# Redoing the beginning of a fused Griffin/mLSTM layer step: modulation products in fp32, norm and first FFN tiles by pairs of row blocks

**Profiler page.** How to read it: one execution, slowest core, us unless ns; L and a number is a source line. 1 busy time by engine, 2 the same in 40 slices (tenths; PEclk the granted TensorE clock), 3 DMA queues, 4 the chain that set the end, 5 groups by cost and what they waited for, 6 DMA issues and landing times.

```text
span 1508.5 us, 29360 instructions
## 1 busy us (share of the span) xinstructions
PE 1439.2 (95%) x11964; PEld 1405.0 (93%) x11964; DVE 728.6 (48%) x1195; ACT 579.2 (38%) x792; POOL 53.0 (4%) x113
## 2 busy tenths in 40 slices
PE   5699999999999898999999999999989999999996
PEld 4599999999999898999989989899979999999996
DVE  4644544544333466757365747754553333333333
ACT  5544444444222256653334345322242323232221
POOL 1000000000000100000011111100000000000000
PEclk8799999999999899999999999999989999999998
DMA  7355554555433421232234434342312232323321
GB/s 250 119 171 163 168 167 153 163 162 167 123 91 87 143 71 57 70 117 85 74 115 142 144 123 152 118 117 85 98 57 92 89 97 83 97 80 92 90 87 56
DMA packets 49586, 173.99 MB, mean 115 GB/s; under 512 B 6608, under 2 KB 6672, under 8 KB 49136
## 3 DMA queue, kind: packets, MB, share of 16 engines
q1 hardware_dynamic: 43200, 151.68, 32.8%
q0 software_dynamic: 6032, 19.25, 3.7%
q10 hardware_dynamic: 288, 2.13, 0.4%
HBM read 161.28 MB, written 11.75 MB: 115 GB/s over the span
## 4 chain that ended last, share of the span: by engine, by line
PE 87%; DVE 6%; DMA 2%; ACT 2%; issue 1%; SPq 0%; DVEq 0%; ACTq 0%
PE big L500 78%; DMA raw<-w_ada 2%; PE bank L518 2%; PE bank L672 2%; DVE w_l L1031 1%; PE bank L664 1%; DVE tb L1081 1%; PE bank L678 1%; DVE xn_l L1102 1%; PE bank L632 1%; ACT w_h L740 1%; PE bank L542 1%; PE bank L696 1%; PE bank L651 0%; PE bank L537 0%
## 5 line engine op out<-in xcount | busy, mean ns | idle before, releaser
L1031 DVE TENSOR_TENSOR w_l<-raw,w_h 128x1024 fp32r<-128x1024 f32 (+2 forms) x289 | 342.4, 1189 | 391.2 <-ACT w_h L740 388.6
L500 PE MATMUL big<-xn_h,w_h 128*128 128x260 f32 x2320 | 476.8, 287 | 15.9 <-DVE xn_l L1102 10.8
L500 PE MATMUL big<-xn_h,w_l 128*128 128x260 f32 x2320 | 470.0, 284 | 0.0
L500 PE MATMUL big<-xn_l,w_h 128*128 128x260 f32 x2320 | 469.1, 284 | 0.0
L740 ACT ACTIVATE w_h<-raw 128x1024 fp32r<-128x1024 f32 (+2 forms) x289 | 294.3, 1022 | 266.9 <-PE big L500 246.3
L500 PEld LDWEIGHTS big<-xn_h,w_h 128*128 128x128 f32 x2320 | 361.6, 190 | 21.2 <-issue 14.9
L500 PEld LDWEIGHTS big<-xn_l,w_h 128*128 128x128 f32 x2320 | 360.4, 190 | 0.0
L500 PEld LDWEIGHTS big<-xn_h,w_l 128*128 128x128 f32 x2320 | 360.2, 190 | 0.0
L500 PE MATMUL big<-hid_h,w_h 128*128 128x260 f32 x704 | 142.4, 283 | 0.0
L500 PE MATMUL big<-hid_h,w_l 128*128 128x260 f32 x704 | 141.7, 283 | 0.0
L500 PE MATMUL big<-hid_l,w_h 128*128 128x260 f32 x704 | 141.6, 283 | 0.0
(11 more groups left out here) (259 smaller groups left out, 1297.6 us busy)
## 6 DMA issues: line engine op xcount, KB each, us to landing
raw<-ff_in SPq DMA_DIRECT2D x88, 512.0 KB, 3.6
raw<-w_mix SPq DMA_DIRECT2D x81, 512.0 KB, 3.6
raw<-w_ada SPq DMA_DIRECT2D x72, 512.0 KB, 4.0
raw<-ff_out SPq DMA_DIRECT2D x32, 512.0 KB, 3.5
cst_c<-st_C POOLq DMA_DIRECT2D x32, 256.0 KB, 4.4
o_Cs<-cst_c POOLq DMA_DIRECT2D x32, 256.0 KB, 3.3
raw<-ff_out SPq DMA_DIRECT2D x16, 384.0 KB, 3.2
x<-xT ACTq DMA_DIRECT2D x2, 1040.0 KB, 7.4
```

The costliest lines, as they stand in the source:

```text
L500: ins = nc.tensor.matmul(out[:, hf, 0:HALF], a[:, w], b[:, k0 + i, hf * HALF:(hf + 1) * HALF], start=first and i == 0 and s == 0, stop=las ...
L1031: V.tensor_tensor(w_l[c % RING][:, from_:width], raw[:, c % RING, from_:width], w_h[c % RING][:, from_:width], ALU.subtract).then_inc(w_lo ...
```

**Old kernel.**

- median of 3 runs: 1511.03 us (1509.14 to 1512.82)
- profiled execution, whole: 1510.29 us
- its span from first to last instruction: 1508.5 us
- PE busy, matmuls: 1439.2 us (95%)
- DVE busy: 728.6 us (48%)
- ACT busy: 579.2 us (38%)
- mean granted TensorE clock: 0.976

**Computes.**

```
mod  = silu(c) @ w_ada + b_ada                       # 9 vectors of 1024 for the prompt and each of 8 samples
sh1, sc1, ga1, sh2, sc2, ga2, sh3, sc3, ga3 = mod
xn   = rms(x) * g1 * (1 + sc1) + sh1                 # rms over the 1024 features of a token
x    = x + 0.5 * ga1 * ((silu(xn @ w_g) * (xn @ w_u)) @ w_ff1_out)
...                                                  # mixer, second FFN, final norm
```

**Change tried.** The 17 first chunks no longer pass the ring: each has its own place in a buffer `adaw`, which lies where the FFN's hidden values come later, and SP issues all their DMAs at the start, without a wait, with the first two FFN chunks behind the eighth. They are not split; PE multiplies them in plain fp32. The stationary operand is `cs32`, silu(c) in 32 columns (9 used, the rest zero), so that the result fills partitions 0 to 31, one column quarter of the array. One PSUM bank (`B_ROWS`) takes all the groups in turn. The order of w_ada is changed on the host: scale and shift of each row block stand next to each other, so that a group of four chunks gives the modulation of two row blocks. The squares come before everything else on ACT and DVE, and the sums, the root and the spread stand among the first groups. The norm runs in four pairs of row blocks, each behind its group, and the first two FFN tiles (t = 0 and 1) take the products of a pair as soon as it is there. The first turn of the loop is therefore `PPMMPMPMM`, with its two first P already done, and it is written out on all four engines.

```diff
+UP1_TURN0 = "PPMMPMPMM"
-C_FFI1 = ADA_FIRST
+C_FFI1 = 0
+ADA_ORDER = [n for kt in range(KT) for n in (SC1 * KT + kt, SH1 * KT + kt)] + list(range(2 * KT, NMOD * KT))
 # SP
             for c in range(ADA_FIRST):
-                if c == RING:
+                if c == 4:
                     sp_.dma_start(badat[:, :], b_ada).then_inc(small_in, 16)
                     sp_.dma_start(vec[:, :, :], vecs).then_inc(small_in, 16)
-                load(c, c, w_ada[c])
+                elif c == 8:
+                    for n in range(2):
+                        load(C_FFI1 + n, C_FFI1 + n, ff1_in[n])
+                sp_.dma_start(adaw[:, c, :], w_ada[c]).then_inc(ada_in[c], 16)
 # PE
+            def first_rows(c):
+                g, n = divmod(c, 4)
+                if n == 0 and g:
+                    pe.wait_ge(rows_taken, g)
+                pe.wait_ge(ada_in[c], 16)
+                for kt in range(KT):
+                    ins = nc.tensor.matmul(bank[B_ROWS][0:32, n * P:(n + 1) * P], cs32[:, kt, :],
+                                           adaw[:, c, kt * P:(kt + 1) * P], start=kt == 0, stop=kt == KT - 1)
+                ins.then_inc(ada_done, 1)
+            def first_products(g):
+                for t in range(2):
+                    pe.wait_ge(w_lo_ready, C_FFI1 + t + 1)
...
+                    for kt in (2 * g, 2 * g + 1):
+                        pe.wait_ge(lo_ready, S_XN1 + 3 * g + 2 + kt % 2)
...
+            for c in range(0, 4): first_rows(c)
+            first_sums()
+            for c in range(4, 6): first_rows(c)
+            first_spread()
+            first_back(0)
+            for c in range(6, 10): first_rows(c)
+            first_back(1)
+            first_products(0)
+            for c in range(10, 12): first_rows(c)
+            first_products(1)
+            for c in range(12, 14): first_rows(c)
+            first_back(2)
+            for c in range(14, 16): first_rows(c)
+            first_products(2)
+            first_back(3)
+            first_rows(16)
+            first_products(3)
+            first_back(4)
 # ACT, after the squares
+            first_take(0)
+            A(rroot[:, :], bank[B_SUMS][:, 0:CH + 1], ACT.Sqrt, bias=eps_t[:, :], scale=1.0 / D).then_inc(root_taken, 1)
+            first_high(0)
+            first_take(1)
+            split(C_FFI1, C_FFI1, arrivals(C_FFI1))
+            split(C_FFI1 + 1, C_FFI1 + 1, arrivals(C_FFI1 + 1))
+            first_high(1); first_take(2); first_high(2); first_take(3); first_high(3); first_take(4)
 # DVE, after the squares
+            V.reciprocal(rroot[:, :], rroot[:, :]).then_inc(root_ready, 1)
+            first_mods(0); first_norm(0); first_mods(1)
+            split(C_FFI1, C_FFI1)
+            split(C_FFI1 + 1, C_FFI1 + 1)
+            first_norm(1); first_mods(2); first_norm(2); first_mods(3); first_norm(3); first_mods(4)
```

More of the change, by code:

```diff
@@ L315, in build @@
         sel0 = sem("sel0")
-        x_in = sem("x_in")
+        x_in = [sem(f"x_in{i}") for i in range(2)]
         small_in = sem("small_in")
@@ L383, in load_ffn @@
                         src = w_i[i * n_p + before] if kind == "P" else w_ada[i * n_m + (ADA_FIRST + before)]
-                        load(base + k, i * len(pattern) + (base + k), src)
+                        if k >= k0:
+                            load(base + k, i * len(pattern) + (base + k), src)
+                first = 1 if base == C_FFI1 else 0
+                if first:
+                    turn(0, UP1_TURN0, 2)
+                with sp_.Fori(first, loops) as i:
+                    turn(i, pattern, 0)
                 base += loops * len(pattern)
@@ new lines, in first_back @@
+            def first_back(g):
+                if g == len(ADA_GROUPS) - 1:
+                    wait_taken(pe, B_ROWS)
+                else:
+                    pe.wait_ge(rows_taken, g + 1)
+                if g:
+                    pe.wait_ge(mods_ready, g)
+                for n in range(ADA_GROUPS[g][1]):
+                    ins = nc.tensor.transpose(bank[B_BACK][:, n * 32:(n + 1) * 32], arow[0:32, g % 2, n * P:(n + 1) * P],
+                                              ident[0:32, 0:32])
+                ins.then_inc(back_done, 1)
@@ L573, in turn @@
                             product(c, i * len(pattern) + c, t, i * (n_p // 2) + t // 2, xn_h, xn_l, 0, KT,
-                                    ready=xn_split if k == 0 else None)
+                                    ready=xn_split if k == 0 and not first else None)
                             n += 1
@@ L842, in _ @@
             act.wait_ge(cs_ready, 1)
+            act.wait_ge(cs_zero, 1)
+            A(cs32[:, :, 0:NB + 1], cs[:, :, :], ACT.Copy).then_inc(cs32_ready, 1)
             A(cs_hl[:, :, 0:NB + 1], cs[:, :, :], ACT.Copy).then_inc(cs_ready, 1)
[L844 to L851, removed]
-                        take_rows(M_ADA0 + ADA_JOBS.index(("rows", g)), first + n, tb[g % 2], n, max(0, g - 1))
@@ L853, in _, with first_take @@
-            act.wait_ge(const_ready, 7)
-            norm(0, M_NORM1, SH1, S_XN1)
+            for kt in range(KT):
+                if kt % (KT // 2) == 0:
+                    act.wait_ge(x_in[kt // (KT // 2)], 16)
+                squares(kt, kt)
+            def first_take(g):
+                first, n = ADA_GROUPS[g]
+                act.wait_ge(ada_done, first + n)
+                if g >= 2:
+                    act.wait_ge(back_done, g - 1)
+                A(arow[0:32, g % 2, 0:n * P], bank[B_ROWS][0:32, 0:n * P], ACT.Copy
+                  ).then_inc(rows_taken if g + 1 < len(ADA_GROUPS) else taken[B_ROWS], 1)
@@ new lines, in first_high @@
+            def first_high(g):
+                pair = slice(2 * g, 2 * g + 2)
+                act.wait_ge(src_ready, g + 1)
+                A(xn_h[:, pair, NP_:T], ys[:, pair, :], ACT.Copy).then_inc(hi_ready, 1)
+                for kt in (2 * g, 2 * g + 1):
+                    if kt < KT - 1:
+                        act.wait_ge(nrm_ready, kt + 1)
+                    else:
+                        wait_taken(act, B_RSTD)
+                    A(xn_h[:, kt, 0:NP_], tb[kt % 4][:, 0:NP_], ACT.Identity,
+                      bias=mod[:, 2 * kt + 1, 0:1]).then_inc(hi_ready, 1)
@@ L1160, in ffn @@
                 if first:
-                    turn(0)
+                    turn(0, UP1_TURN0)
                 with dve.Fori(first, loops) as i:
```

183 lines of the change are left out of this document (136 added, 47 removed).

**After the run.** The kernel now needs 0.9% less time.

| | before | changed |
|---|---|---|
| median | 1510.76 us, 4 runs (1509.14 to 1512.82) | 1497.28 us, 4 runs (1496.47 to 1497.99) |
| ratio to before | | 0.991, 95% interval 0.9893 to 0.9927 |
| profiled execution: span | 1508.5 us | 1494.9 us |
| PE busy | 1439.2 us (95%) | 1442.6 us (97%) |
| ACT busy | 579.2 us | 548.9 us |

13.5 us were won, where 11.5 had been forecast (1499.5 us; it is 1497.3). PE does more work than before and waits less. A second set of runs of the changed kernel, beside the experiments, gave 1496.67 us and a ratio of 0.9911 (0.9897 to 0.9924).

What follows compares the result with a forecast made beforehand. PE, 95% busy, bounds the kernel except at the beginning, held by loads waiting for splits. PE's summed steps put the second turn at 84.5 instead of 96.0 us, 11.5 us earlier: 1499.5 us against the median, range 1495 to 1508 us (0.79).

Steps and rivals of the forecast that it cites:

- the mark: Start of the first FFN loop's second turn (its first product): forecast at 84.5 us instead of 96.00 us.
- Landing: Loads of the first chunks: 1.25 us each with a full queue, PE starting at 10.65 us and waiting for none later.
- Price of a chunk: PE's fp32 modulation products: 1.75 us a chunk at full clock, instead of 0.96 us for 16 products of 18 columns.
- Clock: First chunks on PE: 5 us at half clock from rest before full clock, costing 2.5 us.
- Sums, spread, transposes: PE's norm work among the chunks: sums 1.3 us, spread 1.1 us, each group's four transposes 0.45 us.
- Waits: PE's waits in the first turn for ACT's row copy and DVE's splits and pairs: 7.9 us together.
- FFN products of a pair: 24 products on PE for each pair of row blocks, at 0.12 us each: 2.9 us.
- Rest of the first turn: PE's P, M, P, M, M up to the second turn: 2 x 5.8 + 3 x 0.96 = 14.5 us.
- Changes of shape: Thirteen changes on PE between fp32 chunks and other work: between 0 and 13 x 0.1 us, upper end taken.
- a time won before it is won one to one: From the second turn on the code is the same, so 11.5 us earlier there meant 11.5 us less in all.
- The clock did rise on fp32 products in 32 columns: Rival at the first chunks: such products don't raise the clock; +20 us, 1518.5 to 1519.5 us; chance 0.07.
- Better than that: Rival on DVE's order: shorter waits, without any of the 7.9 us 1491.6 us; chance of under 1495 us 0.05.

Runs made afterwards that it cites:

- the run with cheap products: Changed kernel with both operands of the first chunks' fp32 products read as bf16 upper halves, 8 one-pass products a chunk; 1493.00 us (one run).
- the run with the early clock: Changed kernel with 13 unused fp32 products of the identity on PE ahead of the first chunk; 1494.23 us (one run).

**Why the prediction was right, step by step.**

The forecast for the mark was 84.5 us, it is 81.80 (83.05 in the second profile). The steps stood in the order that the chain has; their sizes:

- *Landing*: as forecast. PE waits for the first chunk alone; 409 GB/s is 1.28 us a chunk. The first product came at 10.13 us, not 10.65.
- *Price of a chunk*: 1.75 us forecast; the records of a chunk lie 0.109 us apart at full clock, 16 of them are 1.75 us: as forecast. The 1.80 of the chain (3.61 for two) holds part of a change of shape.
- *Clock*: 5 us at half clock forecast, 2.9 measured; 8.54 against 7.15 us with full clock is 1.4 us instead of 2.5. This is no constant: over seven runs with fp32 products first the clock rose 2.8 to 5.5 us behind the first one. The forecast took a value near the upper end of what was to be drawn; which one a run draws is luck.
- *Sums, spread, transposes*: 1.3 + 1.55 forecast, 1.21 + 1.57 measured; the later transposes 1.5 forecast, 1.3 measured.
- *Waits*: forecast 0.8, 1.6, 0.45, 2.2, 1.6 and 1.2 (the 0.25 and the 0.95), together 7.9; measured 0.66, 1.53, none, 1.66, 1.47, 0.86, together 6.2. The pair on DVE was priced a little high from the earlier trace rows: the fourth pair's first row block is there at 59.16 us, 3.1 us behind the pair's start at 56.03, where 3.6 had been taken.
- *FFN products of a pair*: 2.9 forecast; 24 products 0.12 us apart are 2.9. The 3.06 to 3.13 of the chain hold part of a change of shape.
- *Rest of the first turn*: 14.5 forecast, 81.80 - 66.85 = 14.95 measured: a P behind a wait takes 6.02 us, and the second turn waits once more for a split.
- *Changes of shape*: 1.3 us taken, some 1.8 us measured. Two of them in PE's timeline, from FFN products to a chunk and from a chunk to FFN products:

```profile
37.43 0.40 PE L623 MATMUL big<-xn_l,w_h 128*128 128x260 f32 x2
37.67 0.40 PE L623 MATMUL big<-xn_h,w_l 128*128 128x260 f32 x2
38.00 0.62 PE L577 MATMUL bank<-adaw,cs 128*32 128x128 f32 x4
...
40.97 0.71 PE L577 MATMUL bank<-adaw,cs 128*32 128x128 f32 x5
41.61 0.51 PE L623 MATMUL big<-xn_h,w_h 128*128 128x260 f32 x2
41.95 0.40 PE L623 MATMUL big<-xn_l,w_h 128*128 128x260 f32 x2
```

Two FFN products take 0.24 us (37.43 to 37.67), but the two ahead of the chunk 0.33 (37.67 to 38.00). Five records of a chunk take 0.55 us, but 0.64 (40.97 to 41.61) ahead of the FFN products, of which the first two then take 0.34 instead of 0.24. So a change costs 0.1 us into a chunk and 0.2 us into FFN products. In the chain the 17 chunks (the first four taken at full clock, 7.15 us) take 1.0 us more than 17 x 1.75, and the four groups of FFN products 0.8 us more than 4 x 2.9; a small part of this stands behind waits. The run with all FFN products in one piece bears it out: 11.71 us instead of 12.40. From a chunk to the spread (23.42 us), both in plain fp32, the distance is 0.20 us instead of 0.11, so the number type alone is not the reason. The Trainium skill, TensorEngine Tiling (Array Packing), Key Properties, says that a change of tiling mode drains TensorE. The trace agrees in that each of these places shows a distance; that a drain is what fills it, no run shows.

These differences are -0.5 (landing) - 1.1 (clock) - 0.3 (sums, transposes) - 1.7 (waits) + 0.5 (rest of the turn) + 0.5 (changes) = -2.6 us; 81.80 - 84.5 is -2.7.

One sentence of the prediction was wrong: that the code behind the mark is the same and a time won before it is won one to one. The turns in the loop became 0.16 us shorter (above), half of it for a reason that stands in the diff: waits that the first turn alone needs are no longer in the loop. And the second norm, far behind, ran at another clock. Windows over its sums, of before, then changed (columns of the earlier trace rows):

```profile
517.40:518.70 1.30, 1.28 (x10) 1.19 (x10) 0.09 (x1) 0.52 (x1) 1.30 (x3) 1.00 0.94 391
```

```profile
501.70:504.00 2.30, 2.25 (x10) 2.21 (x10) 0.14 (x1) 0.56 (x1) 2.30 (x5) 0.50 0.99 415
```

In the changed kernel's profile the clock stays at half for 13.7 us there, in before for 10.2 us, and from the start of the second norm's sums to the start of the last norm's it takes 1480.66 - 501.75 = 978.9 us instead of 1495.11 - 517.40 = 977.7. This is chance, not the change: the second profile of the changed kernel has 10.2 us at half clock there and 976.6 us, the kernel before with ACT's turn written out 13.7 us and 979.1 us. Over all thirteen profiles, old beginnings and new, the clock is at half in three stretches between these two places, for 23.8, 27.3, 30.7 or 34.2 us in all, and the time follows: 976.4 to 976.9 us in the five profiles with 23.8, 978.9 to 979.1 us in the four with 34.2. So the 14.2 us at the mark and the 13.6 us of the spans are each the difference of two draws (14.2 + 1.5 in the turns - 1.2 here - 0.9 behind the last norm's sums, where the changed kernel's clock was lower again, is 13.6). The beginning is drawn too: the four profiles that keep the old one have the mark at 96.00, 95.15, 97.18 and 93.34 us. The ratio from many runs, 0.991, is the better number.

Of the rivals, none came true as a whole. The clock did rise on fp32 products in 32 columns; the loads of weights were hidden (PE and its loads are both busy all of 13 to 18 us, with records 0.11 us apart); the chunks landed at once. "Better than that" was half right as a mechanism: 6.2 of its 7.9 us of waits were there, and some 4 us could be taken away by order alone.

The mechanism was right as far as it went: the chain runs over PE, with the prices read from rows of the kernel before. What the prediction didn't see is how near the work beside PE lies. It counted 30 us of fp32 products as PE's path, and the run with cheap products shows that squares, pairs and splits on DVE and ACT are not much shorter: 22 us less on PE moved the mark by 3.3 us, and by 10.7 at most with the clock held.

**What to carry to other kernels.**

Where a beginning is held by loads, splits and a norm that stand one behind the other, more work on an idle TensorE in place of work on the engines between is worth trying: 17 chunks in plain fp32 cost it nearly twice the time, and 13.5 us were won. Remove one part at a time on the chip before you add up gains: landing at once was worth 8 to 9 us in one setting and 2 in the other, and making the dearest products nearly free was worth 3.3 us, as the clock fell with them. Then look at the order of the engine that serves the bound one: moving three splits and four transposes brought another 4 us, where 3.5 had been forecast. And look for the stretches in which the clock differs between two profiles before you put their difference down to the kernel.

**What the runs showed of the hardware.**

- fp32 products of 128 columns with a stationary operand of 32 columns cost 0.11 us a record at full clock, two records a product, about the 0.106 us that 128 columns come to in the earlier trace rows; their weight loads are hidden. A change between them and FFN products costs 0.1 to 0.2 us on PE.
- Such products raise TensorE's clock to 1.00 within 2.8 to 5.5 us, from run to run at another point, and a wait of 1.5 us may or may not let it fall: in the changed kernel it held through five waits, in the run with the early clock it fell behind one of them for 3.4 us, which cost 1.5 us. The Trainium skill, TensorE: Matmul & The Clock Gate, HAM oscillation — how this bites in real kernels, tells of a kernel that loses the clock again in each wait between its bursts of products. Here one run lost it behind one of its waits, and both profiles of the changed kernel, with the same waits, kept it through all of them.
- The stretches behind the first FFN in which the clock is at half differ between executions of kernels whose code there is the same, 23.8 to 34.2 us in all, and the time over them by up to 2.7 us (976.4 to 979.1 us over thirteen profiles).
- Eight waits at the head of a loop's turn that are always fulfilled cost some 0.08 us a turn when they stand between a late operand and its product; a table load of 1.28 us on ACT beside them cost nothing.
